# A two-layer hybrid decoder on eight cores: the order of the two layers' set-ups, table stores in bfloat16 from the start, and chunk shuffles in one hop

### Which function is being tuned?

```
y_pool = scale * per_group(mean_w(u_pool) - u_pool)          # windows 2, 4, 8, 16 on 4 channel groups
a = exp(lam*dt);  b = ((a - 1)/lam) * B                      # 32 groups, 64 complex states, 16 channels each
h[t] = a*h[t-1] + b*u_ssm[t];  y = Re(C h) + D*u_ssm
y_ssm = zz[:1024] * sigmoid(zz[1024:]),  zz = gelu(y) @ w_glu
x += (sigmoid(g_pool)*y_pool + sigmoid(g_ssm)*y_ssm) @ w_out
x += (gelu(causal_conv3(h2 @ W_g)) * (h2 @ W_v)) @ w_down,  h2 = RMSNorm(x)
```

### Which lines change?

The set-up is cut into pieces, and the first layer's is made first and used where it stands. The second layer's powers follow on VectorE behind the recurrence of unit 0, while shuffle_y(0) runs; its spreading (`spread(1, k)`, `toep_out(1, k)`) and three of the four pools go into tail(0), at the slices that SPREAD names and at m = 1, 3, 5. Both layers' tables are stored; the first's come back during tail(0) (Toep at its end). BT and Cout are written by VectorE as bfloat16, the casts by ScalarE fall away, and TensorE turns BT by a bfloat16 product with an identity. For l = 0 the spreading uses the three main accumulators in place of two halves of the side one. Both shuffles go from SBUF to SBUF, 8 DMAs for a tile. POOL waits for all of X of unit 0 before it loads weights; Sel is loaded behind the first four tiles of weights, and the glu tiles of unit 0 wait for nothing. The set-up's scratch tiles move to the places of X[1], h2 and a_ff, so load_x(1) waits for `setup_end`.

SP, below the list SPREAD:

```diff
+SPREAD = [(0, 1), (2,), (3, 4), (5,), (6,), (7,), (), ()]
...
         def shuffle_u(v):
...
+            if v > 0:
+                e.wait_ge(s_gy, 4 * v)
+            for t in range(4):
+                e.wait_ge(s_us, 4 * v + t + 1)
+                for g in range(8):
+                    e.dma_start(out=U8[:, 8 * t + g, 0:cb], in_=usT(t, cb)[16 * g:16 * g + 16]).then_inc(s_u8[t], 16)
 
         def shuffle_y(v):
             cb = chunks(v)
+            for i in range(4):
+                e.wait_ge(s_y8, 4 * v + i + 1)
+                for g in range(8):
+                    e.dma_start(out=ysT(i, cb)[16 * g:16 * g + 16], in_=Y8(i, cb)[:, g]).then_inc(s_ysl[i], 16)
...
+        store_e(0)
+        shuffle_u(0)
+        store_bc(0)
+        store_toep(0, s_ts[0])
+        shuffle_y(0)
+        store_e(1)
+        store_bc(1)
         e.wait_ge(s_set, 1)
...
         load_x(1)
-        shuffle_y(0)
+
+        e.wait_ge(s_ts[1], 80)
+        load_tables(0, s_t0)
+        store_toep(1, s_tst)
+        e.wait_ge(s_tst, 16)
+        load_toep(0, s_t0t)
```

POOL:

```diff
     def pool_program(e):
-        e.wait_ge(s_setl[0], 48)
-        e.dma_start(out=Sel[:], in_=sel_d).then_inc(s_sel, 16)
+        e.dma_start(out=ident[:], in_=ident_d).then_inc(s_idn, 16)
+        for q in range(4):
+            e.wait_ge(s_x[0][q], 32)
```

TensorE:

```diff
         def head(v, ffn):
...
             for c in range(8):
+                if v == 0 and c == 4:
+                    turn_b(0)
...
         def tail(v):
...
                 if m == 6 and v + 1 < NU:
                     stats("n1", v + 1)
+                if v == 0:
+                    for k in SPREAD[m]:
+                        spread(1, k)
...
-        setup(1)
         stats("n1", 0)
         head(0, -1)
-        setup(0)
+        taps(0)
         for i in range(4):
+            spread(0, 2 * i)
+            spread(0, 2 * i + 1)
             bin_piece(0, i)
         for i in range(4):
             out_piece(0, i)
+        turn_b(1)
+        taps(1)
         tail(0)
```

ScalarE:

```diff
         for t in range(4):
             u_ssm(0, t)
+        bin_out(0)
         for g in range(4):
             u_pool(0, g)
-        e.wait_ge(s_tst, 96)
-        setup(0)
+        taps_out(0)
         factors(0, 0)
+        for k in range(6):
+            toep_out(0, k)
         factors(0, 1)
-        for i in range(4):
+        for k in (6, 7):
+            toep_out(0, k)
+        powers(1, 0)
+        y_out(0, 0)
+        powers(1, 1)
+        for i in range(1, 4):
             y_out(0, i)
+        circle(1)
+        bin_out(1)
+        taps_out(1)
         y_gelu(0)
         tail(0)
```

VectorE (the first lines stand in `setup_powers`):

```diff
+            if l > 0:
+                e.wait_ge(s_sa, 6)
+                e.wait_ge(s_ptp, 9)
+                e.wait_ge(s_ts[0], 96)
...
+        def setup_end():
+            e.wait_ge(s_ptp, 10)
+            e.wait_ge(s_sa, 12)
             e.memset(fpad[:], 0.0).then_inc(s_set, 1)
...
         e.wait_ge(s_const, 32)
-        setup(1)
+        setup_powers(0)
+        square("n1", 0, 6)
+        square("n1", 0, 7)
+        setup_b(0)
         e.wait_ge(s_vec, 32)
+        for m in range(KT):
+            scale("n1", 0, m)
+        for ri in range(2):
+            setup_bt(0, ri)
+        for ri in range(2):
+            setup_cout(0, ri)
...
         state_in(0)
         for k in range(18):
             ssm_step(0, k)
-        setup_end(1)
-        for g in range(4):
-            pool(0, g)
-        pool_history(0)
+        setup_powers(1)
+        setup_b(1)
+        for ri in range(2):
+            setup_bt(1, ri)
+        setup_cout(1, 0)
         y_skip(0)
+        setup_cout(1, 1)
+        setup_end()
+        pool(0, 0)
         tail(0)
```

More of the change, by code:

```diff
@@ L352, in build_program @@
     s_stc = sem("stcs_landed")
-    s_tst = sem("tables_stored")
+    s_ts = [sem("tables%d_stored" % l) for l in range(L)]
+    s_tst = sem("Toep1_stored")
+    s_t0 = sem("tables0_landed")
+    s_t0t = sem("Toep0_landed")
     s_tld = sem("tables_landed")
+    s_dt = sem("act_dt")
+    s_sml = sem("dve_sml")
     s_init = sem("dve_init")
@@ L634, in setup, with spread @@
             ins.then_inc(s_ptp, 1)
-            e.wait_ge(s_sel, 16)
-            e.wait_ge(s_kb, o + 1)
-            for k in range(8):
-                side(k % 2, s_tp, 8 * o + k + 1)
-                e.matmul(pside[:, k % 2, :], lhsT=Sel[:, k, :], rhs=Kb[:].rearrange("p g c -> p (g c)"), start=True, stop=True).then_inc(s_ptp, 1)
+        def spread(l, k):
+            if k == 0:
+                e.wait_ge(s_sel, 16)
+                e.wait_ge(s_kb, l + 1)
+            if l == 0:
+                if k == 0:
+                    e.wait_ge(s_up, 4)
+                elif k >= 3:
+                    e.wait_ge(s_tp, k - 2)
+                out = pmain[k % 3][:, 0, :]
+            else:
+                side(k % 2, s_tp, 8 + k + 1)
+                out = pside[:, k % 2, :]
+            e.matmul(out, lhsT=Sel[:, k, :], rhs=Kb[:].rearrange("p g c -> p (g c)"), start=True, stop=True).then_inc(s_ptp, 1)
         def stats(kind, u):
@@ L962, in tail @@
                     e.activation(out=two(t[m % 2], n), in_=pm(kind, v, m)[:, :, 0:n], func=AF.Tanh, scale=0.5).then_inc(s_sg, 1)
+                if v == 0 and m > 0:
+                    for i in SPREAD[m - 1]:
+                        toep_out(1, i)
                 if m == 5 and v + 1 < NU:
@@ L1186, in setup, with v4 @@
[L1186 to L1201 removed]
+        def v4(t):
+            return t[:].rearrange("p g (q k) -> p g q k", k=8)
@@ L1384, in ssm_step, with y_skip @@
                     sample_state(v)
-        def y_skip(v):
+        def y_skip(v, ts=range(4)):
             cb = chunks(v)
-            for t in range(4):
+            for t in ts:
                 e.wait_ge(s_ysl[t], 128 * (v + 1))
@@ L1482, in tail @@
                             scale("f", v - 1, 4 * (m - 3) + i)
+                if v == 0 and m in (1, 3, 5):
+                    pool(0, (m + 1) // 2)
+                    if m == 5:
+                        pool_history(0)
                 merge(v, m)
@@ L1503, in dve_program @@
                 tick()
-        square("n1", 0, 6)
-        square("n1", 0, 7)
-        for m in range(KT):
-            scale("n1", 0, m)
-        setup_end(0)
-        e.wait_ge(s_tst, 96)
-        setup(0)
         state_in(0)
```

348 lines of the change are left out of this document (174 added, 174 removed).

### What did one profiled run look like?

The page is one execution under the profiler, slowest core; times in us unless marked ns, Lnnn a source line. Parts: engine busy times, 40 slices in busy tenths (PEclk is TensorE's granted clock), DMA queues, the critical chain, the costliest instruction groups (busy, mean ns, idle before and its releaser), DMA issues.

```text
span 2041.5 us, 31299 instructions; the slowest of 8 cores (2017.9 to 2041.5 us)
## 1 busy us (share of the span) xinstructions
PE 1707.5 (84%) x11680; PEld 1093.9 (54%) x11680; DVE 1132.5 (55%) x1539; ACT 618.6 (30%) x784; POOL 182.5 (9%) x349
## 2 busy tenths in 40 slices
PE   0422239999999998899998799999989989998986
PEld 0111116666666665566655466666656656665644
DVE  7355344586345784446783346783455874556622
ACT  2626024333124332133332033333233322223311
POOL 0000001110110111010101010101101101100100
PEclk9565559999999998999999899999989989998988
DMA  7040524765894765995667995668667648664793
GB/s 173 18 116 0 114 37 84 127 107 105 162 189 82 143 105 90 203 225 98 118 102 95 99 210 102 120 103 141 101 177 137 108 82 154 122 127 72 107 87 97
DMA packets 140579, 236.78 MB, mean 116 GB/s; under 512 B 74832, under 2 KB 81232, under 8 KB 139600
## 3 DMA queue, kind: packets, MB, share of 16 engines
q0 software_dynamic: 49680, 167.53, 51.6%
q1 hardware_dynamic: 90752, 67.25, 12.3%
HBM read 370.53 MB, written 33.00 MB: 198 GB/s over the span
## 4 chain that ended last, share of the span: by engine, by line
PE 59%; DVE 15%; DMA 12%; issue 5%; ACT 4%; SPq 4%; DVEq 0%; ACTq 0%; POOL 0%; POOLq 0%
PE pm L787 12%; PE pm L792 10%; PE pm L725 9%; PE pm L809 8%; PE pm L756 5%; PE pm L667 5%; PE pm L734 4%; DMA ysT<-scr 4%; SPq L482 2%; DVE T L1042 2%; DVE cb L1045 2%; PE pside L651 2%; DMA scrx<-X 1%; DMA scr<-Y 1%; PE pside L706 1%
## 5 line engine op out<-in xcount | busy, mean ns | idle before, releaser
L787 PE MATMUL pm<-h,wr 128*128 128x346 bf16 (+1 forms) x2112 | 346.0, 316 | 22.9 <-DVE a_ff L1042 14.1
L809 PE MATMUL pm<-a_ff,wr 128*128 128x344 bf16 (+1 forms) x2112 | 322.0, 316 | 33.7 <-DMA wr<-down_tiles 23.1
L792 PE MATMUL pm<-h,wr 128*128 128x344 bf16 (+1 forms) x2112 | 335.3, 311 | 0.0
L1045 DVE SCALAR_TENSOR_TENSOR cb<-pm,vecs,cb 128x688 f32<-128x688 f32 (+1 forms) x264 | 247.7, 938 | 144.5 <-ACT cb L1009 94.5
L809 PEld LDWEIGHTS pm<-a_ff,wr 128*128 128x128 bf16 x2112 | 209.3, 99 | 145.4 <-issue 36.7
L787 PEld LDWEIGHTS pm<-h,wr 128*128 128x128 bf16 x2112 | 202.1, 98 | 143.2 <-issue 35.1
L792 PEld LDWEIGHTS pm<-h,wr 128*128 128x128 bf16 x2112 | 205.8, 97 | 109.4
L725 PE MATMUL pm<-h,wr 128*128 128x344 bf16 (+1 forms) x1536 | 248.8, 316 | 14.5 <-ACT tz L962 14.5
L1025 ACT ACTIVATE cb<-cb 128x688 f32<-128x688 f32 (+1 forms) x132 | 103.1, 781 | 337.2 <-DVE cb L1045 337.2
L725 PEld LDWEIGHTS pm<-h,wr 128*128 128x128 bf16 x1536 | 152.5, 100 | 95.9 <-issue 16.7
L734 PE MATMUL pm<-gy,wG 128*128 128x344 bf16 (+1 forms) x768 | 125.3, 313 | 53.2 <-ACT gy L941 49.2
(11 more groups left out here) (171 smaller groups left out, 1481.1 us busy)
## 6 DMA issues: line engine op xcount, KB each, us to landing
wr<-up_tiles POOLq DMA_DIRECT2D x132, 512.0 KB, 6.0
wr<-down_tiles POOLq DMA_DIRECT2D x66, 512.0 KB, 8.2
wr<-gate_tiles POOLq DMA_DIRECT2D x48, 512.0 KB, 8.8
wr<-u_tiles POOLq DMA_DIRECT2D x24, 512.0 KB, 6.2
wG<-glu_tiles POOLq DMA_DIRECT2D x48, 256.0 KB, 9.8
wr<-out_tiles POOLq DMA_DIRECT2D x24, 512.0 KB, 5.1
X<-x_tT SPq DMA_DIRECT2D x16, 344.0 KB, 12.5
scrx<-X SPq DMA_DIRECT2D x16, 344.0 KB, 15.0
```

Of the source, the lines that this page charges most:

```text
L787: ins = e.matmul(p_g[:, hi, 0:n + 2], lhsT=wt[:, k, 0:128], rhs=h2[:, k, hi * n:hi * n + n + 2], start=k == 0, stop=k == KT - 1)
L792: ins = e.matmul(p_v[:, hi, 0:n], lhsT=wt[:, k, 128:256], rhs=h2[:, k, 2 + hi * n:2 + hi * n + n], start=k == 0, stop=k == KT - 1)
L809: ins = e.matmul(pt[:, hi, 0:n], lhsT=wt[:, f % 16, :], rhs=a_ff[:, k, hi * n:hi * n + n], start=k == 0, stop=k == FT - 1)
L1045: return e.scalar_tensor_tensor(out=out, in0=a, scalar=s, in1=c, op0=op0, op1=op1)
```

### What were the times without the change?

| what | us |
|---|---|
| median of 3 runs | 2058.98 |
| lowest and highest of them | 2054.85, 2072.3 |
| the profiled execution's own time | 2043.35 |
| its span, from the first to the last instruction, on the slowest core (4) | 2041.5 |
| spans of all cores | 2017.9 to 2041.5 |

### What was expected?

Before 292 us VectorE, ScalarE and DMA take turns, VectorE idle 115 us; from there TensorE bounds. -133 + 12 - 6 = -127 from 2043.35 gives 1916; with 15.6 carried over, 1931. Range 1899 to 1966.

### Faster or slower?

The edit saved 6.0% of the run time.

The changed kernel runs in 0.9404 of the time of the kernel before, 95% interval 0.9367 to 0.9442: about 6% faster. Its median was 1965.09 us against 2061.8; that median holds runs of up to 2196.7 us in which the chip granted one half of its cores a lower clock, and the ratio, which the rest of this document goes by, leaves such runs out (without them 1933.78 to 1943.62). The forecast was 1931 from 2058.98, a ratio of 0.938.

The account below looks back on a forecast made before the run.

Parts of the forecast that it names:

- The mark: Start of the first gate product in unit 0: moves from 292.3 to 159.1 us, 133 us sooner (bounds 118 to 141).
- the bound of 141: Upper bound on the gain up to the first gate product: bfloat16 sums at double rate, 6, and TensorE's 3.4 lag gone.
- tail(0): Stretch behind the first gate product: grows by 12 us (3 to 30) through Toep's eight copies and three pools.
- the step for head(0): TensorE's c = 4 to 7 behind BT's turning in unit 0: at first at half clock (4.5 us), 11.5 us in all.
- Units 1 to 5: Shuffles of these units: -6 us (-20 to +15), about half of x_down's 10.7 us of TensorE waits.
- The cover of the second set-up: Unit 0: shuffle_y(0) lands by 137 and VectorE comes 13 us later, so the shuffle is hidden.
- The carry-over of 15.6 us: Whole time: the shown runs' median of 2058.98 stands 15.6 above the profiled execution's 2043.35, unexplained; added to the forecast.
- More than counted: Rival, chance 0.17: memory hop also delayed weights; the 33.8 us of waits fall by half and more: 1900 to 1915.
- Contention takes back part: Rival, chance 0.20: tables, X and gates collide in tail(0) and first up-pairs; 25 to 40 us lost, 1951 to 1966.
- The slow one-hop shuffles: Rival, chance 0.04: pieces from 16 partitions queue on few ports, holding y_skip and x_down in five units; 2107 at 45 us later.

### Why the prediction came out as it did

The two profiles differ by 2041.5 - 1931.9 = 109.6 us: -137.0 up to the first gate product, +18.4 in tail(0), +9.0 behind it. The forecast had -133, +12, -6, which is -127. The timed runs differ by 0.0596 of 2061.8, 123 us.

- **The mark: right, 4 us too cautious.** 155.28 where 159.1 was forecast. Squares at 24.9 (26.3 in the forecast), end of the h 40.9 (42.2), end of BTib 54.7 (56.1): X and the u tiles cost nothing, as I took it, and the bfloat16 sums took 2.29 us like the float32 ones. TensorE was later than VectorE by 1.1 and not by 3.4, so that the recurrence ran from 71.7 to 104.3. The first shuffle was slower than forecast (27.3 us of issues in place of 20.5) and hidden all the same. From y_skip to the gate product: 8.6, as forecast. (Of the sums, 3.9 us from the recurrence to the first Y is 4.3 by the earlier trace rows, and the bound of 141 adds up to 142; nothing here hangs on either.)
- **tail(0): the mechanism right, the term mis-sized, +18.4 on core 4 where I took +12.** The waits that I counted are there and sum to 12.3 us. I left out what comes with them: the half clock behind three of them (1.2 + 1.7 + 1.8 = 4.7) and the eight spreads themselves, some 0.25 us each on TensorE: 6.7 us that it is busy longer. I had the half clock in the step for head(0), and in the rival on contention, but not in this sum. The 4.7 and 12.3 are core 4's; without Toep's copies tail(0) falls by 11 to 12 us in the mean.
- **Units 1 to 5: the step that failed, -6 forecast, +9.0 measured on core 4 and +9.6 in the mean.** Of this the change itself has 0 to 9, by five profiles on cores never at 0.81; the rest, on core 4 all of it, is the lower clock. Half of the mechanism was right: x_down's waits go in every kernel with one hop, and one hop is worth 8.7 us once nothing else is late. What failed is that other waits would stay as they were: the change as it stands doesn't get that gain, since the state stores cost more in it (32 to 42 us) than in the kernel before (27). In the kernel before their packets took 13.0% of the engines from 1950 to 2000 us and o_cp landed after 33.5 us, in the changed one 27.2% of 40 us and 47.1. That they cost more is measured; why they do so (they may meet the weights at another moment) is not shown.
- **The cover of the second set-up: right.** 13 us forecast, some 14 seen, and with the whole hop in memory put back the mark did not move.
- **The carry-over of 15.6 us: wrong in kind.** It is no part of the kernel but of the runs shown: the kernel before has medians from 2046 to 2064 on three chips. The changed kernel's profiled execution was the fastest of the runs named above, at most 10 us below the others. The total, 1931, was close partly by luck: this term cancels the misses in tail(0) and in the units.
- **The rivals.** "More than counted" rested on reading as two effects of shuffle_y. Half of that was wrong: the waits for down tiles belonged to a store that I had not looked for. A view of the DMAs of that stretch by queue and packets would have shown it before. Its place in the sum is the opposite of what that rival gave it: left in place it cost, packed it gains 32 to 38 us. "Contention takes back part" gave 25 to 40 us the times 1951 to 1966, where 1931 and these are 1956 to 1971. It had a place, not the one that it named: no gate tile was late in tail(0) on core 4 at a DMA share of 0.79. The slow one-hop shuffles did not come: ysT landed after at most 15.5 us, against 33.2.

### What carries over to other kernels?

A wait is named after the transfer that was late, not after the one that made it late: where a load is slow at an ordinary share of bytes, look at packets by queue in that stretch before putting the wait down to its neighbour. Where work moves into a stretch that TensorE bounds, count each new wait of some 2 us with the half clock that can stand behind it; it did behind three of five here, and made each nearly twice as long. Before a difference of some us is put down to a change, look at the granted clock of each core: here half of the cores made a false repeat of it. And a gain that another delay hides is no loss: with that delay removed, the one-hop shuffles gave what the waits had promised.

### What did the runs show of the hardware?

- Stores of 8 and 64 bytes a piece held up the loads of another queue: 5,664 packets for 0.20 MB took 27.2% of the 16 engines for 40 us, 288 packets 1.6%. The Trainium skill, "DMA: Bandwidth & Descriptors", section "Why small descriptors are slow (HBM only)", puts a fixed cost on each packet to or from memory and none such on transfers within SBUF. The stores agree with the first half; for the second, the shuffle's 172-byte pieces landed in 2.0 us within SBUF and in 2.2 from memory, no difference.
